# A hybrid Fourier / convolution / mLSTM layer: the value columns of the input projection made token-major

## The edit

The four value chunks of each half are replaced by four pieces of two input-feature blocks each. A piece's 512 KB of weights hold all 512 value columns for 256 of the 1024 input features (the host arranges them so); the size of the load and the split into high and low parts stay. In a piece the tokens are stationary (a 128-token tile of `hT`) and 512 value columns move; each of the five token tiles accumulates over all four pieces in a PSUM bank of its own (4, 5, 6, 7 and 0 or 2). After the last piece ScalarE copies the five banks straight into `vaug`, each as its tile is done. The transposes and the copies into `fbuf` are gone. Waits that count evicted chunks (`cm_ev`) are renumbered, and the second output-gate chunk waits until all five banks are read.

```diff
+        vw = weight_parts[:, :].rearrange("p (r v k n) -> p r v k n", r=2, v=2, k=2)
...
+    EV = NCH - NH
+    VBANK = ((4, 5, 6, 7, 0), (4, 5, 6, 7, 2))
+
+    def evacuated(n):
+        h, c = divmod(n, NCH)
+        return h * EV + (c if c <= V0 else V0 if c < O0 else c - NH)
...
 # ScalarE
-            def v_tokens(j):
-                act.wait_ge(vtr_ps, h * NH + j + 1)
...
-                nc.scalar.activation(vaug[:, 5 * h:5 * h + 2, j, 0:HD],
-                                     psum[:, 4, 0:2 * P].rearrange("p (t e) -> p t e", e=HD), ACT.Copy).then_inc(v_ok, 1)
-                nc.scalar.activation(vaug[:, 5 * h + 2:5 * h + 5, j, 0:HD],
-                                     psum[:, 5, 0:3 * P].rearrange("p (t e) -> p t e", e=HD), ACT.Copy).then_inc(v_ok, 1)
-
-            for j in range(NH):
...
-                nc.scalar.activation(fbuf[:, j % 2].rearrange("p (g t) -> p g t", g=2),
-                                     psum[:, 2 * (n % 2):2 * (n % 2) + 2, 0:GW], ACT.Copy).then_inc(cm_ev, 1)
-                if j >= 1:
-                    v_tokens(j - 1)
-            v_tokens(NH - 1)
+            for j in range(NH - 1):
                 if h == 0:
                     store_sample(HTILES + j)
+                high_after(n0 + V0 + j)
...
+            for i in range(HTILES):
+                if i < HTILES - 1:
+                    act.wait_ge(vtok_ps, h * (HTILES - 1) + i + 1)
+                else:
+                    act.wait_ge(cm_ps, n0 + O0)
+                nc.scalar.activation(vaug[:, h * HTILES + i, :, 0:HD], psum[:, VBANK[h][i], :].rearrange("p (j e) -> p j e", e=HD),
+                                     ACT.Copy).then_inc(v_ok, 1)
+            high_after(n0 + V0 + NH - 1)
...
 # TensorE
-            def v_transposes(j):
-                pe.wait_ge(cm_ev, n0 + V0 + j + 1)
-                g = h * NH + j
-                if g >= 1:
-                    pe.wait_ge(v_ok, 2 * g)
+            def v_piece(c):
+                n = n0 + V0 + c
+                r = n % 2
+                pe.wait_ge(wlo_ok, n + 1)
                 for i in range(HTILES):
-                    bank, col = (4, i) if i < 2 else (5, i - 2)
-                    last = nc.tensor.transpose(psum[:, bank, col * P:(col + 1) * P],
-                                               fbuf[:, j % 2, i * P:(i + 1) * P], ident[:, :])
-                last.then_inc(vtr_ps, 1)
-
-            for j in range(NH):
-                n = n0 + V0 + j
-                chunk(n % 2, n + 1, n - 1)
-                if j >= 1:
-                    v_transposes(j - 1)
-            v_transposes(NH - 1)
+                    bank = VBANK[h][i]
+                    if c == 0 and bank == 6:
+                        pe.wait_ge(part_ok, 14 * (h + 1))
+                        pe.wait_ge(ada_ev, 4 + 14 * h + 13)
+                    if c == 0 and bank < 4:
+                        pe.wait_ge(cm_ev, evacuated(n0 + V0))
+                    for kk in range(2):
+                        k = 2 * c + kk
+                        for xv, wv in ((0, 0), (0, 1), (1, 0)):
+                            last = nc.tensor.matmul(psum[:, bank, :], hT[:, xv, k, i * P:(i + 1) * P], vw[:, r, wv, kk],
+                                                    start=(k == 0 and wv == 0 and xv == 0), stop=(k == KD - 1 and xv == 1))
+                    if c == NH - 1 and i < HTILES - 1:
+                        last.then_inc(vtok_ps, 1)
+                last.then_inc(cm_ps, 1)
+
+            for c in range(NH):
+                v_piece(c)
             with pe.Fori(0, 2) as i:
                 for j in range(2):
                     n = n0 + O0 + j
-                    chunk(n % 2, i * 2 + (n + 1), i * 2 + (n - 1))
+                    if j == 1:
+                        pe.wait_ge(v_ok, HTILES * (h + 1))
+                    chunk(n % 2, i * 2 + (n + 1), i * 2 + evacuated(n0 + V0 - 1 + j))
...
 # host
+    w_chunks = chunked(np.concatenate([gates, w_in[:, :2816]], axis=1))
+    v0, heads = 15, NH * HD
+    w_chunks[v0:v0 + NH] = w_in[:, v0 * P - P:v0 * P - P + heads].reshape(NH, 2, P, heads).transpose(0, 2, 1, 3).reshape(NH, P, KD, P)
```

More of the change, by code:

```diff
@@ L359, in program @@
     cm_ev = sem("cm_ev")
-    vtr_ps = sem("vtr_ps")
+    vtok_ps = sem("vtok_ps")
     v_ok = sem("v_ok")
@@ L1027, in _ @@
                     slot(i, j)
-            act.wait_ge(cm_ev, n0 + 7)
+            act.wait_ge(cm_ev, h * EV + 7)
             nc.scalar.activation(PT[:, h, GT:GT + 2], PT[:, h, GT:GT + 2], ACT.Sigmoid).then_inc(gt_sig, 1)
@@ L1038, in _ @@
                 slot(6, j)
-            def v_tokens(j):
-                act.wait_ge(vtr_ps, h * NH + j + 1)
[L1042 to L1045, removed]
-                nc.scalar.activation(vaug[:, 5 * h:5 * h + 2, j, 0:HD],
-                                     psum[:, 4, 0:2 * P].rearrange("p (t e) -> p t e", e=HD), ACT.Copy).then_inc(v_ok, 1)
-                nc.scalar.activation(vaug[:, 5 * h + 2:5 * h + 5, j, 0:HD],
-                                     psum[:, 5, 0:3 * P].rearrange("p (t e) -> p t e", e=HD), ACT.Copy).then_inc(v_ok, 1)
-            for j in range(NH):
-                n = n0 + V0 + j
+            for j in range(NH - 1):
                 if h == 0:
                     store_sample(HTILES + j)
[L1055 to L1062, removed]
-                nc.scalar.activation(fbuf[:, j % 2].rearrange("p (g t) -> p g t", g=2),
-                                     psum[:, 2 * (n % 2):2 * (n % 2) + 2, 0:GW], ACT.Copy).then_inc(cm_ev, 1)
-                if j >= 1:
-                    v_tokens(j - 1)
-            v_tokens(NH - 1)
+                high_after(n0 + V0 + j)
+            if h == 0:
+                store_sample(HTILES + NH - 1)
+                act.wait_ge(zero_out, 16)
+            else:
+                act.wait_ge(u_ok, 4)
+                act.wait_ge(gstep, GSTEPS)
+                act.wait_ge(gm_out, 64)
+            for i in range(HTILES):
+                if i < HTILES - 1:
+                    act.wait_ge(vtok_ps, h * (HTILES - 1) + i + 1)
+                else:
+                    act.wait_ge(cm_ps, n0 + O0)
+                nc.scalar.activation(vaug[:, h * HTILES + i, :, 0:HD], psum[:, VBANK[h][i], :].rearrange("p (j e) -> p j e", e=HD),
+                                     ACT.Copy).then_inc(v_ok, 1)
+            high_after(n0 + V0 + NH - 1)
             if h == 0:
@@ L1080, in _ @@
         ada_row(modrow(2)[:, 3 * P:4 * P], 1, 32)
-        act.wait_ge(cm_ev, 2 * NCH)
+        act.wait_ge(cm_ev, 2 * EV)
         for h in range(2):
@@ L1346, in input_transposes @@
                     pe.wait_ge(xn_ok, HTILES * (h + 1))
-                    pe.wait_ge(x_pos, 2 * (HTILES - PT_TILES)) if h == 0 else pe.wait_ge(v_ok, 2 * NH)
+                    pe.wait_ge(x_pos, 2 * (HTILES - PT_TILES)) if h == 0 else pe.wait_ge(v_ok, HTILES)
                 if k == 1 and h == 1:
@@ L1384, in _ @@
             input_transposes(1)
-            chunk(n0 % 2, n0 + 1, n0 - 1 if h else None, True)
+            chunk(n0 % 2, n0 + 1, evacuated(n0 - 1) if h else None, True)
             def ada_slot(j, full, before, rows):
@@ L1396, in slot @@
                 n = n0 + 1 + j
-                chunk(n % 2, i * 2 + (n + 1), i * 2 + (n - 1) if n > 1 else i * 2)
+                chunk(n % 2, i * 2 + (n + 1), i * 2 + evacuated(n - 1) if n > 1 else i * 2)
                 first = h == 0 and j == 0 and isinstance(i, int)
@@ L1405, in _ @@
                     slot(i, j)
-            def v_transposes(j):
-                pe.wait_ge(cm_ev, n0 + V0 + j + 1)
-                g = h * NH + j
-                if g >= 1:
-                    pe.wait_ge(v_ok, 2 * g)
-                for i in range(HTILES):
-                    bank, col = (4, i) if i < 2 else (5, i - 2)
-                    last = nc.tensor.transpose(psum[:, bank, col * P:(col + 1) * P],
-                                               fbuf[:, j % 2, i * P:(i + 1) * P], ident[:, :])
-                last.then_inc(vtr_ps, 1)
-            for j in range(NH):
-                n = n0 + V0 + j
-                chunk(n % 2, n + 1, n - 1)
-                if j >= 1:
-                    v_transposes(j - 1)
-            v_transposes(NH - 1)
+            def v_piece(c):
+                n = n0 + V0 + c
+                r = n % 2
+                pe.wait_ge(wlo_ok, n + 1)
+                for i in range(HTILES):
+                    bank = VBANK[h][i]
[14 more added lines that the diff above has]
+                v_piece(c)
             with pe.Fori(0, 2) as i:
@@ L1426, in _ @@
                     n = n0 + O0 + j
-                    chunk(n % 2, i * 2 + (n + 1), i * 2 + (n - 1))
+                    if j == 1:
+                        pe.wait_ge(v_ok, HTILES * (h + 1))
+                    chunk(n % 2, i * 2 + (n + 1), i * 2 + evacuated(n0 + V0 - 1 + j))
                     if h == 1:
+                        if j == 0:
+                            pe.wait_ge(v_ok, 2 * HTILES)
```

(13 more changed lines are left out.)

## The computation

```python
def trunk_layer(x, cvec, C0, n0, m0, lp):
    ...
    h = rmsnorm(x, g1) * (1.0 + sc1) + sh1
    p = h @ w_in                        # 1024 -> 256 + 512 + 4 * 512 + 16
    xa, xb, xc = jnp.split(p, [D_FOURIER, D_FOURIER + 2 * D_CONV], axis=-1)
    out_c, C_out, n_out, m_out = mlstm_mix(xc, b_gate, g_mh, C0, n0, m0)
    mix = jnp.concatenate([fourier_mix(xa, w_fnet), conv_mix(xb, w_dw, b_dw, ln_g, ln_b, w_pw), out_c], axis=-1)
    x = x + ga1 * (mix @ w_out)
    h = rmsnorm(x, g2) * (1.0 + sc2) + sh2
    x = x + ga2 * moe(h, w_router, b_router, w_eg, w_eu, w_ed)
    return x, C_out, n_out, m_out

def mlstm_mix(xc, ...):
    q, k, v, o, g = jnp.split(xf, [D_MLSTM, 2 * D_MLSTM, 3 * D_MLSTM, 4 * D_MLSTM], axis=-1)
    ...
    # in every chunk of 128 tokens the values are the moving operand, tokens on the contracted axis:
    num = inter[..., None] * jnp.einsum('bhtd,bhde->bhte', qc, C) + jnp.einsum('bhts,bhse->bhte', s, vc)
    C_new = decay[..., None, None] * C + jnp.einsum('bhsd,bhse->bhde', kw, vc)
    ...
```

## The kernel as it stood

| | before |
|---|---|
| time, median of 3 runs | 1049.64 us (1049.42 to 1055.51) |
| span of the profiled execution | 1047.6 us |
| PE busy | 999.9 us (95%) |
| PE weight load busy | 806.3 us (77%) |
| VectorE busy | 691.1 us (66%) |
| ScalarE busy | 446.8 us (43%) |
| GpSimd busy | 206.3 us (20%) |
| chain that ended last, PE's share | 84% (L1377, the projection's matmul, 31%) |
| L1377, 128x320, x2208 | 341.4 us busy, 313 ns mean |
| granted TensorE clock, 40 slices | 9 tenths or more in every one |

### One profiled run, no edit

The page is one execution under the profiler, slowest core; times in us unless marked ns, Lnnn a source line. Parts: engine busy times, 40 slices in busy tenths (PEclk is TensorE's granted clock), DMA queues, the critical chain, the costliest instruction groups (busy, mean ns, idle before and its releaser), DMA issues.

```text
span 1047.6 us, 18888 instructions
## 1 busy us (share of the span) xinstructions
PE 999.9 (95%) x6283; PEld 806.3 (77%) x6284; DVE 691.1 (66%) x1130; ACT 446.8 (43%) x883; POOL 206.3 (20%) x240
## 2 busy tenths in 40 slices
PE   6899999999999999999989999987899999999997
PEld 3799999989999998789985667765566666666665
DVE  3543888146689851438996454668767676777778
ACT  2543322244232222858982222222445455454534
POOL 3010000000000000302582000001345343535313
PEclk9999999999999999999999999999999999999999
DMA  9953343222334312332236332346688889888757
GB/s 366 343 200 120 124 153 124 101 101 82 120 135 135 115 61 69 114 110 64 71 74 252 117 121 103 120 174 265 249 249 275 282 262 305 281 287 285 197 158 284
DMA packets 58301, 184.58 MB, mean 176 GB/s; under 512 B 7780, under 2 KB 20710, under 8 KB 52102
## 3 DMA queue, kind: packets, MB, share of 16 engines
q1 hardware_dynamic: 48920, 151.02, 40.0%
q0 software_dynamic: 7632, 27.79, 11.1%
q10 hardware_dynamic: 1696, 5.10, 1.2%
HBM read 149.73 MB, written 34.16 MB: 176 GB/s over the span
## 4 chain that ended last, share of the span: by engine, by line
PE 84%; DVE 7%; ACT 4%; issue 2%; DMA 1%; POOL 0%; ACTq 0%; POOLq 0%; DVEq 0%
PE psum L1435 43%; PE psum L1377 31%; PE psum L1708 2%; PE psum L1301 1%; PE psum L1317 1%; DMA RW<-h_scratch,idxc 1%; PE psum L1392 1%; PE psum L1600 1%; PE psum L1550 1%; DMA gvec<-in_gvec 1%; PE psum L1730 1%; PE psum L1306 1%; DVE RE L2243 1%; PE psum L1356 1%; DVE RA L2268 0%
## 5 line engine op out<-in xcount | busy, mean ns | idle before, releaser
L1377 PE MATMUL psum<-input_parts,weight_parts 128*128 128x320 f32 x2208 | 341.4, 313 | 2.9 <-DVE input_parts L1849 2.9
L1377 PEld LDWEIGHTS psum<-input_parts,weight_parts 128*128 128x128 f32 x2208 | 327.4, 190 | 11.9 <-issue 6.9
L972 ACT ACTIVATE weight_parts<-RW 128x1024 fp32r<-128x1024 f32 x46 | 48.6, 1058 | 227.1 <-PE psum L1377 221.0
L1856 DVE TENSOR_TENSOR weight_parts<-RW,weight_parts 128x1024 fp32r<-128x1024 f32 x46 | 56.3, 1225 | 116.5 <-ACT weight_parts L972 116.4
L1435 PE MATMUL psum<-expert_parts,row_of_slot 128*128 128x512 f32 x377 | 123.6, 396 | 2.2 <-DVE slot_parts L2396 1.1
L1435 PE MATMUL psum<-RB,RW 128*128 x270 | 121.9, 599 | 2.6 <-ACT heads_weight L1228 1.4
L1435 PEld LDWEIGHTS psum<-RB,RW 128*128 128x128 f32 x270 | 49.5, 192 | 56.6 <-issue 56.6
L1435 PEld LDWEIGHTS psum<-expert_parts,row_of_slot 128*128 128x128 f32 x377 | 70.7, 188 | 24.9 <-issue 10.4
L780 POOL TENSOR_TENSOR RE<-RE,RA 2x2304 f32<-2x2304 f32 (+1 forms) x2 | 9.0, 4517 | 355.5 <-DMA RA<-in_b_ada 355.4
L1435 PE MATMUL psum<-expert_parts,heads_weight 128*128 128x512 f32 x162 | 65.5, 458 | 0.0
L2415 DVE TENSOR_TENSOR expert_parts<-RB,expert_parts 128x1024 fp32r<-128x1024 f32 x54 | 63.5, 1217 | 1.7 <-ACT expert_parts L1249 1.2
(11 more groups left out here) (398 smaller groups left out, 1679.1 us busy)
## 6 DMA issues: line engine op xcount, KB each, us to landing
RB<-in_w_exp SPq DMA_DIRECT2D x48, 1024.0 KB
RW<-in_w_in SPq DMA_DIRECT2D x46, 512.0 KB, 4.0
RW<-in_w_ada SPq DMA_DIRECT2D x34, 512.0 KB, 3.3
RA<-in_w_ada SPq DMA_DIRECT2D x10, 512.0 KB, 14.2
RW<-gm_scratch SPq DMA_DIRECT2D x20, 256.0 KB, 3.5
h_scratch<-RE SPq DMA_DIRECT2D x10, 512.0 KB, 2.7
acc_scratch<-RA SPq DMA_DIRECT2D x10, 512.0 KB, 3.6
RB<-acc_scratch SPq DMA_DIRECT2D x10, 512.0 KB, 8.4
```

The source lines that it names most:

```text
L972: nc.scalar.activation(spl[:, r, 0], raw[:, r], ACT.Copy).then_inc(whi_ok, 1)
L1377: last = nc.tensor.matmul(psum[:, 2 * r + g, 0:GW], spl[:, r, wv, k], hT[:, xv, k, g * GW:(g + 1) * GW], start=(k == 0 and wv == 0 and xv ...
L1856: nc.vector.tensor_tensor(spl[:, r, 1], raw[:, r], spl[:, r, 0].bitcast(F32), ALU.subtract).then_inc(wlo_ok, 1)
```

## A guess before measuring

The prediction took TensorE to bound the kernel where the change acts. From 1049.6 us it took 10.3 us of value work and waits and 3.0 us of half clock, giving 1036.3 us; prediction 1036.5 us, range 1033 to 1041.5.

## Measured

The kernel now needs 1.1% less time.

The kernel with the change took 1037.43 us (median of 4 runs, 1035.47 to 1038.31) against 1049.53 us of the kernel before (4 runs, 1043.58 to 1055.51) on the same chip: ratio 0.9887, 95% interval 0.9853 to 0.9921, so 12.1 us faster, with an interval of about 8 to 15 us. Timed again on another chip it took 1035.37 us (6 runs) against 1049.07 us (14 runs): ratio 0.9863, interval 0.9820 to 0.9906. Faster both times.

The account below looks back on a forecast made before the run.

Parts of the forecast that it names:

- the values are TensorE's own time: Input projection: TensorE bounds it; a half's values, 120 matmuls of 512 columns at 0.23 us, should take 27.6 us.
- 10.3 us leave the two stretches of value work: First value matmul to first output-gate matmul, both halves: 65.5 us before, 55.2 after, all TensorE's own time or its wait.
- half clock behind the wait costs 1.5 us per half: Chunk behind the 2.00 us wait for ScalarE: clock 0.50 lengthens it; without the wait about 1.5 us per half goes, 3 in all.
- nothing is lost later: After the projection: no loss of the gain expected, since what follows is mostly TensorE again.
- VectorE's 6.96 us of taps and split per piece wouldn't hold up TensorE: Half 1: taps 5.73 us plus split 1.23 us just exceed the 6.9 us piece; over 4 us of slack, no wait.
- the five banks in which the values are summed bring no wait: Inside each half: bank waits and half-clock matmuls were the strongest way to end slower, about 1052 us; slower had chance 0.03.

## Looking back

### Why the prediction was right

The forecast was 1036.5 us (1033 to 1041.5), faster; measured were 1037.43 us (12.1 us less than before) and, on another chip, 1035.37 us (13.7 less). The main cause of the gain: TensorE's own stretch of instructions from the first value matmul to the end of the projection, which nothing else hides, got shorter, from 257.2 to 242.1 us in the first two profiles. It is five things, of which the last is chance. A half-clock piece is a few microseconds in which TensorE was granted half its clock:

| part | how it is measured | us |
|---|---|---|
| two waits for ScalarE, ahead of the last transposes of each half | 2 x 2.23 from start to start; 2.00 idle each | 4.5 |
| half clock behind these two waits | the same instructions at half and at full clock: 30.3 and 28.7 us, 8.82 and 7.20 us | 3.2 |
| 40 transposes gone | 40 x 0.094; 40 put back lengthened it by 4.6 | 3.8 |
| 384 matmuls of 320 columns became 240 of 512 | 8 x (7.11 - 6.84) | 2.2 |
| sum of what the change took away | | 13.7 |
| a third half-clock piece, at the start of half 1, behind a wait that the change leaves in place | half 1 up to its values took 128.33 us before and 127.00 with the change; the piece came in four of eight profiles, in one of two with the change | 1.3 |
| sum | | 15.0 |

**That the values are TensorE's own time: right.** With the change TensorE was busy in all of the 27.34 us of each half's values, 27.6 were forecast. 40 transposes put back, whose results nobody reads, lengthened the stretch by 4.6 us.

**That 10.3 us leave the two stretches of value work (65.5 us before, 55.2 forecast): right.** It was 5.63 + 5.21 = 10.8 us, as the new matmuls came 0.228 us apart and not 0.23.

**That half clock behind the wait costs 1.5 us per half: right in size (1.6 us), too sure in kind.** With the last five transposes of each half merely moved behind the next chunk, the wait and the half clock behind it were gone in both halves, and the stretch fell to 249.8 and 248.3 us; that small step alone made the kernel 11.0 us faster in one comparison and 7.4 us in the other. But the half clock is not fixed to the wait. The kernel before, profiled twice, showed it in half 0 once (192 matmuls in 29.56 us) and once not (28.41 us), behind the same 2.00 us. With a wait of 3.17 us put back into both halves of the changed kernel, the clock fell to 0.50 behind one and stayed at 1.00 behind the other. So the 3.0 us that the forecast took as certain came in three cases of four. The Trainium skill, "TensorE: Matmul & The Clock Gate", Part 1, says that the monitor behind the clock gate is free-running and doesn't start with the kernel, so that the moment of a change of clock varies from run to run; by that, the same wait may or may not be followed by half clock, and the traces agree (29.56 and 28.41 us behind the same 2.00 us).

**That nothing is lost later: right, though one pair of profiles looks otherwise.** The experts' part took 6.0 us more in the profile after than in the one before. It is scatter: the kernel before itself had 320.2 us there in one profile and 327.3 us in another, the changed one 326.2 and 321.3. The two long ones have 5 and 6% DMA in the chain that ended last, the two short ones 1%. The mixers took 309.3 and 309.9 us before, 309.1 and 309.5 with the change.

**That VectorE's 6.96 us of taps and split per piece wouldn't hold up TensorE, the split having over 4 us of slack: right.** A piece took 6.84 us, and VectorE had no idle time between taps and split in the last two pieces of half 1; the last split still ended 4.2 us before it was needed, and TensorE waited for none.

**That the five banks in which the values are summed bring no wait: right.** TensorE had no idle time before any of the 240 new matmuls, and ScalarE's last copy ran under the next chunk.

The forecast's centre lies within 1.2 us of both medians. That is in part luck: the half clock was counted as certain, and the two medians of the changed kernel are themselves 2.1 us apart.

Was the whole change needed, or only the two waits away? On one chip the change took 1035.37 us, the moved transposes alone 1041.68 us, the kernel before 1049.07 us. In the stretches, with equally many half-clock pieces, the first two are 6.2 us apart, near the 6.0 us of the transposes and the wider matmuls in the table. So of the 13.7 us rather more than half (7.7) is the wait and the half clock behind it, and 6.0 us is the shorter work. Not all of the 6.2 us need reach the end: with the moved transposes the mixers were 1.6 to 2.1 us shorter than with the change (307.4 and 307.5 against 309.1 and 309.5 us), for a reason that isn't shown. On that one chip the runs differed by 6.2 us in the mean, with a standard error of 1.6 us; an earlier pair of medians, from different chips, was only 1.9 us apart. That the full change is faster than the moved transposes is shown; by how much in the time of the kernel is open between some 3 and 9 us.

### What to carry to other kernels

When an operand is wanted with the other axis in front, look first whether the product can be made that way round (stationary and moving exchanged): it takes away the transposes, an extra eviction and the round trip between engines at the end of the stage, and it lets 512 columns move at a time. If that is too much work, put other TensorE work between the eviction and the transpose that needs it: here moving five transposes per half gave rather more than half of the gain in the traces.

Where a kernel is TensorE's from end to end, count a change in its stretch of the trace, between two marks, and in several profiles. Look also whether a part that differs is one that the change touches: here 1.3 us of the stretch were a half-clock piece that comes and goes. Single times of this kernel scatter by 1%, and 6 and 9 runs on one chip gave a difference only to about 3 us either way. Read the mean granted clock of every run beside its time.

### What the runs showed of the hardware

In the projection a matmul cost its columns and a fixed part, as far as two widths can show it. With a new stationary block each time, 320 columns came at a distance of 7.11 / 48 = 0.1481 us and 512 columns at 27.34 / 120 = 0.2278 us. The difference, 0.0797 us for 192 columns, is 0.415 ns per column, which is the 2.4 GHz level; what is left is 0.2278 - 512 x 0.000415 = 0.015 us per matmul. 144 matmuls fewer at 0.015 us are the 2.2 us of the table. Transposes of 128 columns don't lie on this line: they came 0.093 us apart where it gives 0.068. The Trainium skill, "TensorE: Matmul & The Clock Gate", under "Wait — 56ns, not 53.3ns?", gives about 2.5 ns over the columns' time for matmuls in a row at full clock; here, with a weight load of 128 columns to each, it was six times that, and the measurement decides. By the page's figure the recut alone would have saved an estimated 144 x 0.0025 = 0.4 us.

TensorE's clock after a wait isn't settled by the length of the wait. 2.00 us of idle time were followed by a piece at 0.50 three times and once by none in two profiles of one kernel, and 3.17 us by one and by none in a single profile. The 2.00 us stand between five transposes and five more, and no run here separates the wait from the transposes around it. A half-clock piece cost 1.2 us (29.56 - 28.41 us) to 1.6 us (8.82 - 7.20 us) in the matmuls behind it. Among 35 runs of the kernel before, a mean granted clock lower by 0.001 went with 1.2 to 1.3 us more. The same program also differed by 3.0 us in its first 161 us (160.96 and 157.96 us) and by 7.1 us in the experts' part.
